# Dealing the first layer's experts to two streams by their number of jobs

**Profiler page.** The page is one execution under the profiler, slowest core; times in us unless marked ns, Lnnn a source line. Parts: engine busy times, 40 slices in busy tenths (PEclk is TensorE's granted clock), DMA queues, the critical chain, the costliest instruction groups (busy, mean ns, idle before and its releaser), DMA issues.

```text
span 1887.5 us, 22813 instructions
## 1 busy us (share of the span) xinstructions
PE 1495.9 (79%) x8862; PEld 903.4 (48%) x8863; DVE 643.3 (34%) x1329; ACT 374.8 (20%) x722; POOL 349.4 (19%) x346
## 2 busy tenths in 40 slices
PE   4999898897587897692878989889899657856674
PEld 2666577545432342240546676858586533222221
DVE  0154334322211111014348574756665331100112
ACT  2133223412100000002242333233240310000000
POOL 0030020002110001104053243342432011101102
PEclk6999998998599998896889999999999869987787
DMA  9943521733297899853413021230301369899892
GB/s 362 289 160 131 152 91 45 268 134 134 103 356 248 294 300 379 322 187 134 138 44 84 14 81 37 58 92 6 102 3 55 120 239 368 278 348 346 326 344 90
DMA packets 208257, 342.62 MB, mean 182 GB/s; under 512 B 39600, under 2 KB 98736, under 8 KB 208048
## 3 DMA queue, kind: packets, MB, share of 16 engines
q1 hardware_dynamic: 163744, 203.08, 32.1%
q0 software_dynamic: 29312, 113.25, 16.3%
q10 hardware_dynamic: 15120, 25.18, 4.3%
HBM read 308.44 MB, written 33.03 MB: 181 GB/s over the span
## 4 chain that ended last, share of the span: by engine, by line
PE 42%; issue 28%; DVE 12%; ACT 5%; DMA 4%; POOL 3%; DVEq 3%; POOLq 2%; SPq 1%; ACTq 0%
PE PS L1503 5%; PE PS L910 3%; PE PS L421 3%; PE PS L720 3%; PE PS L217 2%; PE PS L1643 2%; DMA slots<-in_ada_w_dram 2%; PE PS L730 2%; PE PS L1625 2%; PE PS L896 1%; PE PS L1670 1%; PE PS L1715 1%; POOL slots L694 1%; POOLq L692 1%; PE PS L1256 1%
## 5 line engine op out<-in xcount | busy, mean ns | idle before, releaser
L720 PE MATMUL PS<-slots,SCR 128*64 128x512 f32 x1344 | 332.7, 652 | 124.7 <-DMA slots<-in_moe_w_up_dram 124.6
L720 PEld LDWEIGHTS PS<-slots,SCR 128*64 128x64 f32 x1344 | 113.0, 151 | 339.2 <-issue 196.3
L806 DVE SCALAR_TENSOR_TENSOR SCR<-SCR,PS 128x256 f32<-128x256 f32 x42 | 17.7, 421 | 428.8 <-ACT SCR L778 428.8
L730 PE MATMUL PS<-slots,SCR 128*64 128x512 f32 x672 | 153.3, 606 | 9.0 <-DMA slots<-in_moe_w_down_dram 8.2
L778 ACT ACTIVATE SCR<-PS 128x256 f32<-128x256 f32 x42 | 16.1, 384 | 622.4 <-PE PS L720 622.4
L694 POOL DMA_DIRECT2D slots<-in_moe_w_gate_dram x32 | 25.1, 784 | 474.0 <-issue 251.2
L1503 PE MATMUL PS<-HT,slots 128*128 128x512 f32 (+1 forms) x288 | 106.4, 525 | 0.0
L730 PEld LDWEIGHTS PS<-slots,SCR 128*64 128x64 f32 x672 | 54.7, 139 | 94.2 <-issue 80.8
L1625 PE MATMUL PS<-slots 128*128 128x128 f32 x576 | 79.3, 297 | 11.5 <-DVE slots L2105 8.6
L217 PE MATMUL PS<-slots,COND 128*32 128x512 f32 x384 | 58.0, 732 | 35.6 <-DMA slots<-in_ada_w_dram 33.6
L1625 PEld LDWEIGHTS PS<-slots 128*128 128x128 f32 x576 | 75.5, 212 | 18.1 <-issue 14.5
(11 more groups left out here) (373 smaller groups left out, 2378.4 us busy)
## 6 DMA issues: line engine op xcount, KB each, us to landing
slots<-in_ada_w_dram SPq DMA_DIRECT2D x24, 2048.0 KB, 8.3
slots<-in_moe_w_gate_dram SPq DMA_DIRECT2D x32, 1024.0 KB, 12.6
slots<-in_moe_w_up_dram SPq DMA_DIRECT2D x32, 1024.0 KB, 16.6
slots<-in_moe_w_down_dram SPq DMA_DIRECT2D x16, 2048.0 KB, 12.6
slots<-in_moe_w_gate_dram POOLq DMA_DIRECT2D x32, 1024.0 KB, 9.1
slots<-in_moe_w_up_dram POOLq DMA_DIRECT2D x32, 1024.0 KB, 12.4
slots<-in_moe_w_down_dram POOLq DMA_DIRECT2D x16, 2048.0 KB, 9.3
hg<-SCR SPq DMA_DIRECT2D x25, 512.0 KB, 6.7
```

The costliest lines, as they stand in the source:

```text
L720: mm = pe.matmul(PS[SUB * f:SUB * f + SUB, 2 + v, :].rearrange("p (a n) -> p a n", a=2), x, slots[:, HALF_SLOT[v][half], k % 4:8:4, 256 * ...
L730: mm = pe.matmul(PS[SUB * h:SUB * h + SUB, 6 + v, :], x, wd[:, f, h, :], start=(f == 0), stop=(f == 3))
```

**Timings so far.**

- time, median of three: 1891.38 us
- profiled execution: 1889.35 us, span 1887.5 us
- TensorE busy: 1495.9 us (79%)
- VectorE busy: 643.3 us (34%)
- GpSimd busy: 349.4 us (19%)
- TensorE idle ahead of the gate and up products (L720), both layers: 124.7 us, 124.6 of it for a load of up weights
- HBM read and written: 308.44 MB and 33.03 MB

**Reference program.**

```python
def routed_moe(h, router_w, router_b, w_gate, w_up, w_down):
    scores = jax.nn.sigmoid(jnp.einsum('bld,de->ble', h, router_w).astype(jnp.float32))
    sel = scores + router_b
    # group-limited top-2 over sel -> idx; weights normalised to gates[..., e]
    ...
    out = jnp.zeros(h.shape, jnp.float32)
    for e in range(N_EXPERTS):          # 16 experts, D_MODEL 1024, D_EXPERT 512
        he = (jax.nn.silu(h @ w_gate[e]) * (h @ w_up[e])) @ w_down[e]
        out = out + gates[..., e:e + 1] * he
    return out.astype(h.dtype)
```

**Modification.** For layer 0 alone, VectorE ranks the experts by their jobs with a 16 by 16 comparison, and a table maps ranks to places. Experts 0 and 1 keep the first place of each stream, since their weights are loaded before the jobs are known. Stream 0 then takes the ranks 0, 3, 4, 7, 8, 11, 12 of the other fourteen, from many jobs to few, and stream 1 the ranks 13, 10, 9, 6, 5, 2, 1, from few to many. The expert of each place is written to JOBS, and the queues that load weights read it from there and use it as the index into the weight tensors.

```diff
@@ shape_constants
+    experts = np.arange(N_EXP)
+    put("tie", np.broadcast_to(np.where(experts < 2, 1000.0, 15.0) - experts, (P, N_EXP)).astype(np.float32))
+    down, up = [0, 3, 4, 7, 8, 11, 12], [13, 10, 9, 6, 5, 2, 1]
+    put("rank_of_place", np.broadcast_to(np.array([0] + [r + 2 for r in down] + [1] + [r + 2 for r in up], np.float32),
+                                         (P, N_EXP)))
+    put("place_at", np.broadcast_to((experts // N_STREAM * (MAX_IT + 1)).astype(np.float32), (P, N_EXP)))
@@ router_dve
-            dve.tensor_scalar(by_stream, base.rearrange(by_expert, s=2), 1.0, None, ALU.max)
+            if n == 0:
+                dve.tensor_scalar(need, base, 1.0, None, ALU.max)
+                drain()
+                dve.scalar_tensor_tensor(rank_key, need, 16.0, cst("tie"), ALU.mult, ALU.add)
+                drain()
+                dve.tensor_tensor(v3(pairs, 16), narrow(rank_key, 16, 16), wide(rank_key, 16, 16), ALU.is_gt)
+                drain()
+                dve.tensor_reduce(rank, v3(pairs, 16), AX.X, ALU.add)
+                drain()
+                dve.tensor_tensor(v3(placed, 16), wide(cst("rank_of_place"), 16, 16), narrow(rank, 16, 16), ALU.is_equal)
+                drain()
+                dve.tensor_tensor(v3(pairs, 16), v3(placed, 16), narrow(need, 16, 16), ALU.mult)
+                drain()
+                dve.tensor_reduce(jobs, v3(pairs, 16), AX.X, ALU.add)
+            else:
+                dve.tensor_scalar(by_stream, base.rearrange(by_expert, s=2), 1.0, None, ALU.max)
...
-            dve.tensor_tensor(base, base, cst("stream_at"), ALU.add)
+            if n == 0:
+                dve.tensor_tensor(place_base, place_base, cst("place_at"), ALU.add)
+                dve.tensor_tensor(v3(pairs, 16), v3(placed, 16), narrow(index[:, 0:16], 16, 16), ALU.mult)
+                drain()
+                dve.tensor_reduce(expert_at, v3(pairs, 16), AX.X, ALU.add)
+                drain()
+                dve.tensor_tensor(v3(pairs, 16), placed.rearrange("p (a e) -> p e a", e=16),
+                                  narrow(place_base, 16, 16), ALU.mult)
+                drain()
+                dve.tensor_reduce(base, v3(pairs, 16), AX.X, ALU.add)
+            else:
+                dve.tensor_tensor(base, base, cst("stream_at"), ALU.add)
...
+            if n == 0:
+                dve.tensor_copy(JOBS[:, EXPERT_AT:EXPERT_AT + N_EXP], expert_at)
@@ moe_weights
+                if p > 0 and n == 0:
+                    at = EXPERT_AT + N_STREAM * v + p
+                    e = eng.value_load(JOBS[0:1, at:at + 1], min_val=0, max_val=N_EXP - 1)
...
-                                      w[n, e, 512 * half:512 * half + 512, :].rearrange("(k p) n -> p k n", p=P)
+                                      w[n, ds(e, 1), 512 * half:512 * half + 512, :].rearrange("o (k p) n -> p (o k) n", p=P)
...
-                              moe_w_down[n, e].rearrange("(f p) n -> p f n", p=P)).then_inc(w_dn[v], 16)
+                              moe_w_down[n, ds(e, 1)].rearrange("o (f p) n -> p (o f) n", p=P)).then_inc(w_dn[v], 16)
```

More of the change, by code:

```diff
@@ L53 @@
               ("rope", 2 * 2 * 32), ("first4", 4), ("first16", 16), ("job_index", MAX_IT),
-              ("ada_sel", 2), ("stream_at", N_EXP)]
+              ("ada_sel", 2), ("stream_at", N_EXP), ("tie", N_EXP), ("rank_of_place", N_EXP), ("place_at", N_EXP)]
 PARAM_COLS = [("norm", 4 * KD), ("cond", 2 * KD), ("ada_b", 96), ("lora_mu", 3), ("router", KD * 16),
@@ L458, in build @@
         TAB_ORD, TAB_CUM, TAB_J, TAB = 0, 2 * MAX_IT, 2 * MAX_IT + N_EXP, 2 * MAX_IT + N_EXP + 2
-        JOBS = stack.enter_context(nc.sbuf_tensor("JOBS", [P, DEPTH * TAB], I32))
+        JOBS = stack.enter_context(nc.sbuf_tensor("JOBS", [P, DEPTH * TAB + N_EXP], I32))
+        EXPERT_AT = DEPTH * TAB
         FIRST_J = sb("FIRST_J", [P, 1])
@@ L521, in router_dve @@
             rowf = w[:, 940:940 + TOP_K * NT]
+            pairs, placed = split(w[:, 960:], [256, 256])
+            need, rank_key, rank, place_base, expert_at = split(w[:, 1472:], [16] * 5)
             def v3(ap, c):
@@ L604, in router_dve @@
             drain()
-            dve.tensor_tensor(base.rearrange(by_expert, s=2), cum.rearrange("p (s e) -> p e s", s=2), by_stream,
-                              ALU.subtract)
+            if n == 0:
+                dve.tensor_tensor(place_base, cum, jobs, ALU.subtract)
+            else:
+                dve.tensor_tensor(base.rearrange(by_expert, s=2), cum.rearrange("p (s e) -> p e s", s=2), by_stream,
+                                  ALU.subtract)
             for v in range(2):
```

**Forecast.** Weight loads were taken to bound layer 0's expert loop only where both streams ask together. 35 us saved, less 12 for single changes and 4.5 for ranking, gave 18 us (7 with four pairs); taking 15, it predicted 1876 us, range 1858 to 1891.

**Outcome.** Slower: a run takes 0.76% more time than it did.

Beside the kernel before, the changed kernel takes 1.0076 times as long, 95% interval 1.0051 to 1.0101: 1905.38 us (median of five) against 1891.38 us. By the ratio that is 14 us more, between 10 and 19. The profiled execution has a span of 1908.6 us.

A forecast was written before the change was run, and what follows sets the result against it.

The forecast's parts named there:

- That loads bound the loop, and that they did so in the old kernel where both streams changed together: Layer 0's expert loop: 70.0 of 320.0 us lie in six intervals, each behind an iteration where both streams asked.
- Still twelve iterations, and three paired changes left (four if the unseen last expert of stream 0 had one job): Layer 0's expert loop: three paired changes instead of six, at 11.7 us each, remove 35 us; with four, 23 us.
- That where one stream alone changed nothing would be late, but for 4 us in each of three single changes of stream 1: Stream 1's queue: 27.5 us of chain in a 22.7 us iteration, taken as 4 us each, 12 us lost.
- That the ranking would cost 4.5 us ahead of the row scatter: VectorE ahead of the row scatter: about eleven small added operations, with drains 4.5 us lost.
- The sum: Whole kernel: 35 - 12 - 4.5 = 18 us gained, or 7 with four pairs; 15 us taken.
- The way to a slower kernel: Stream 1's chain stalls every single change by 8 us, four pairs remain: about 1897 us; chance of slower 0.09.

**Why the prediction was wrong.**

The forecast was 1876 us (1858 to 1891), faster; the kernel takes 1905.38 us, ratio 1.0076 (1.0051 to 1.0101). In what follows, a paired change is an iteration of layer 0's expert loop in which both streams ask for a new expert's weights, a single change one in which only one stream does; an iteration that waits for no weights takes 22.7 us, and what the loop takes above eleven of these, 250.0 us, is what late weights cost. The main cause is that the deal makes stream 1 change its expert in six iterations running, and GpSimd, which asks for stream 1's weights, drains before each part (half of gate and up, or down) and so lets no two parts of an expert be under way together: 29.2 us for an expert, in iterations of 22.7 us. Three changes of stream 1 alone then cost 32.6 us. With the experts back in their old places, and the ranking and the register addresses kept, the kernel was at ratio 1.0011 (0.9996 to 1.0027). With GpSimd's drains taken out of layer 0 and all else of the change kept, TensorE waited for no weights of stream 1 behind those three and the kernel took 1873.32 us (ratio 0.9903, 0.9869 to 0.9937).

- **That loads bound the loop, and that they did so in the old kernel where both streams changed together.** Right. The 70.0 us above 250.0 us lay in six intervals, each behind an iteration with two requests.
- **Still twelve iterations, and three paired changes left (four if the unseen last expert of stream 0 had one job).** It had one, so there are four, and stream 1 changes in six iterations running, not five. The four cost 42.7 us, so 27.3 us went, between the forecast 35 and 23. The reason given for twelve iterations, that stream 1 had twelve jobs already, isn't one: stream 1 now has ten, and the twelve are stream 0's.
- **That where one stream alone changed nothing would be late, but for 4 us in each of three single changes of stream 1.** This is the step that failed. The three cost 7.2, 11.7 and 13.7 us. Its basis was one expert of stream 1 with nothing ahead of it in the queue, near the end of the old loop: 27.5 us from first request to last landing, 4.8 us more than an iteration's 22.7. It was the only single change of stream 1 in the old loop, and TensorE waited for none of its parts. In a row the chain was 29.2 us with no load of stream 0 beside it and 34.0 us on average, 11.3 us more than an iteration: the lag is handed to the next expert, and the late part then meets stream 0's loads (a half issued at 614.62 with stream 0's at 613.44 to 617.33). The forecast also took the spacing as a property of the queue, and did not ask what GpSimd did in the 6 to 8 us marked "issue" ahead of the later parts. It was the drain, which the old kernel has too.
- **That the ranking would cost 4.5 us ahead of the row scatter.** Right: 4.8 us by the trace.
- **The sum.** With measured terms it is 27.3 - 32.6 - 4.8, or 10 us slower, at the low end of the measured 10 to 19. The rest of the 14 us isn't assigned. In the profiled pair of runs, stretches that the change doesn't touch are longer too: GpSimd's first load of stream 1, ahead of the router, begins 5.7 us later (449.35 to 455.08), and from 120 to 180 us the granted clock was 0.86 after and 0.94 before. As the profiles are one of each, that may be their difference alone.
- **The way to a slower kernel.** The forecast named it: stream 1's chain stalls every single change by 8 us and four pairs remain, about 1897 us. It is what happened, with 10.9 us each (32.6 us for three), and it deserved more than a chance of 0.09.

Rivals that fell: late loads because of addresses from registers (the old places with such addresses gave a loop of 318.3 us, before 320.0), and bytes too close together (the same deal with all of layer 0's weights asked for by SyncE gave a loop of 279.1 us and 1856.91 us, ratio 0.9797). With the two streams exchanged, so that SyncE's stream has the many single changes, the free and the late ones exchanged places too, and the kernel took 1888.10 us, ratio 0.9963 (0.9940 to 0.9987): faster than before, though the drains were still in it.

The deal itself does what was hoped for where the queues can follow. It is worth 15 us where SyncE asks for both streams' weights (1871.88 us with the old places, 1856.91 us with the new), and 20 us in two queues without the drains (ratio 1.0008 with the old places, 0.9903 with the new).

**What to carry to other kernels.**

Before spreading loads more evenly, look at each queue by itself: add up how long one full set of its requests takes in a row, and compare that with the period in which the new schedule wants it. A schedule that is even over both queues may be at the limit of one of them for many iterations running. And when an issuing engine stands idle for about one transfer time ahead of each request, see what its sequencer does there; an instruction meant to order two small operations may be waiting for a transfer.

**What the runs showed of the hardware.**

- **A drain on GpSimd lasted until its own earlier transfers had landed.** In both layers' loops of the changed kernel medians were 8.9 us ahead of a half and 13.7 us ahead of a down weight, with landings and ends of drains within 0.3 us of each other in the three cases followed; with none of its transfers under way it took 0.36 us at the least (at 760.8 us, 14 us behind the landing of its last load) and 1.4 us at the loop's first part.
- **Paired changes cost more through two queues than through one.** With the drains gone and the experts in their old places, six pairs cost 65.5 us through SyncE and GpSimd and 43.1 us through SyncE alone, in the order in which buffers came free. With the new deal it was 44.6 and 29.1 us for the whole loop. Whether it is the sharing or GpSimd's kind of queue (software_dynamic on the page, SyncE's hardware_dynamic) that costs this isn't shown. The Trainium skill, DMA: Bandwidth & Descriptors, section "Queues, rings and completion order", says that each transfer engine takes turns between the queues that have work for it, packet by packet. By that rule a half that is needed first shares the rate with one needed later, and the trace agrees as far as it goes: with the new deal, two queues and no drains, stream 0's second half, which is needed first, was late by 13.5 and 14.3 us in two pairs, and with one queue TensorE's longest wait ahead of a gate or up product was 4.8 us. How the packets were interleaved was not looked at.
- **A wait for weights is paid twice.** Of the nine groups of sixteen gate and up products behind such a wait in the changed kernel's loop, eight took 5.0 to 6.3 us; sixteen take 3.65 us where nothing is waited for. Over these eight the granted clock was 0.57 to 0.72, between its two levels (1.2 and 2.4 GHz), behind waits of 2.9 to 11.1 us. The ninth took 3.65 us at a granted clock of 1.00, behind a wait of 3.6 us, so the length of the wait alone doesn't tell. Over the whole loop with the new deal the granted clock was 0.91 in the changed kernel and 0.98 with all of layer 0's weights asked for by SyncE.
